# One program for the stick-breaking sums and the sparse heads, and a 640-key row block cut as 384 and 256 columns

### What does this kernel compute?

```python
h = rmsnorm(x, norm_g)                                  # x: 1024 x 2048
parts = h @ w_in                                        # q, k, v, gates of both groups, indexer
# group A: stick-breaking, 8 heads x 128
z = q @ k.T * scale                                     # strictly causal
w = exp(log_sigmoid(z) + reverse_cumsum(log_sigmoid(-z)))
o_sb = head_rmsnorm(w @ v) * silu(sb_gate)
# group B: sparse, 8 query heads on 2 kv heads
score = sum_i relu(q_idx_i @ k_idx.T) * w_idx_i         # 16 indexer heads
sel = top_k(score, 256)                                 # 32 rounds of 8
o_dsa = head_rmsnorm(softmax(q_d @ k_d[sel].T) @ v_d[sel]) * silu(dsa_gate)
out = rmsnorm(x + concat(o_sb, o_dsa) @ w_out)
```

### What was edited?

`attend` no longer opens a block of its own. It returns one program for each engine, and `project` calls these behind (and partly inside) its own; they share buffers that both stages now borrow (`Lent`), and the PSUM bank `acc_own`, in which the sums are read in place, without the copy to `stage`. Four units of `w_out` are loaded during chunks 10 to 13 and two split before the sums end. The first transposes and the second score now stand around the last `values`, which is in two halves. The output projection runs two units later against the heads than before. Two rounds of the top 256 that stood beside the projections move into the chunks. The 640-key block is done as 384 and 256 columns; the 256 are 128 from each half of the token tensor `y`.

```diff
-ROUNDS_AT = [1, 2, 3, 2, 3, 2, 3, 2, 3, 2, 1, 2, 2, 2, 0, 0]
-EARLY_ROUNDS = 2
-assert EARLY_ROUNDS + sum(ROUNDS_AT) == ROUNDS
+ROUNDS_AT = [1, 2, 3, 3, 3, 2, 3, 3, 3, 2, 1, 2, 2, 2, 0, 0]
+assert sum(ROUNDS_AT) == ROUNDS
...
+OUT_EARLY = 10
...
-ROUND_AT_PIECE = {ALONE_END + 2 + n_: n_ for n_ in range(EARLY_ROUNDS)}
...
+def spans_of(keys):
+
+
+    if keys == HALF + P:
+        return [(0, keys - 2 * P, 0), (keys - 2 * P, 2 * P, HALF)]
+    return [(s, min(HALF, keys - s), s) for s in range(0, keys, HALF)]
...
+        share, left, rstd = lent.share, lent.left, lent.rstd
+        raw = lent.raw + [share, left]
+        w_hi, w_lo = [[tile[:, r * PIECE:(r + 1) * PIECE] for r in range(SPLIT)] for tile in (lent.w_hi, lent.w_lo)]
+        w_hi += [tile[:] for tile in joint_hi]
...
+        def tokens_of(part, k, s, n):
+
+            half, at = divmod(s, HALF)
+            chunk = (y_hi, y_lo)[part][half][:, k, :]
+            if at + n <= HALF:
+                return chunk[:, at:at + n]
+            first = chunk[:, at:HALF]
+            between = y.shape[2] * KT * HALF - at
+            assert n == 2 * (HALF - at)
+            return bass.AP(first.tensor, first.offset, [first.ap[0], [between, 2], first.ap[1]])

         def is_ik(p):

...
+                if OUT_EARLY <= k < OUT_EARLY + OUT_RAW:
+                    load_out(k - OUT_EARLY)
...
+            load_rest()
...
+            nc.gpsimd.memset(head.half_power[:], -0.5).then_inc(head.power_set, 1)
+            sparse_heads.gpsimd(pool)
...
+            split_out, softmax, attend_rest = sparse_heads.scalar(act)
             for k in range(1, KT):
                 scale_sums(k - 1)
                 if k + 1 < KT:
                     split_x(k + 1)
+                if k == MARK_AT:
+                    act.wait_ge(piece_done, len(WP))
+                    split_out(0)
...
+            softmax(0)
+            split_out(1)
             scale_sums(KT - 1)
-            act.wait_ge(head.sc_read, 1)
-            softmax_of(nc, work[:], head, 0).then_inc(head.exped, 1)
-            act.wait_ge(valued, KT)
-            nc.scalar.activation(o_sb[:, 0:HALF], o[:, 0:HALF], ACT.Copy).then_inc(copied[0], 1)
+            attend_rest()
...
-                sums = acc[b % 2][:, 0:width]
+                sums = acc[b % 2]
...
+                for s, w, at in spans_of(width) if width == HALF + P else [(0, width, 0)]:
+                    ins = nc.vector.tensor_tensor(stage[:, s:s + w], sums[:, at:at + w], rstd[:, s:s + w], ALU.mult)
+                ins.then_inc(read_out, 1)
...
-                if p in ROUND_AT_PIECE:
-                    round_of_eight(ROUND_AT_PIECE[p])
...
+            split_out, attend_rest = sparse_heads.vector(dve)
...
-                before = EARLY_ROUNDS + sum(ROUNDS_AT[:k])
+                before = sum(ROUNDS_AT[:k])
                 for n in range(before, before + ROUNDS_AT[k]):
                     round_of_eight(n)
...
-            dve.wait_ge(head.scored, 1)
-            dve.wait_ge(bias_made, 1)
-            lowest_of(nc, work[:], sc, sel_bias, head, 0).then_inc(head.sc_read, 1)
-            dve.wait_ge(valued, KT)
-            nc.vector.tensor_copy(o_sb[:, HALF:SEQ], o[:, HALF:SEQ]).then_inc(copied[1], 1)
-            dve.wait_ge(copied[1], 1)
+            dve.wait_ge(piece_done, len(WP))
+            split_out(0)
+            attend_rest()
...
-                for s in range(0, keys, HALF) if only is None else [only * HALF]:
-                    toks, half = slice(0, min(HALF, keys - s)), s // HALF
-                    out = sums[:, s:s + toks.stop]
...
-                        continue
-                    nc.tensor.matmul(out, w_hi[r][:, cols], y_hi[half][:, k, toks], start=k == 0, stop=False)
-                    nc.tensor.matmul(out, w_hi[r][:, cols], y_lo[half][:, k, toks], start=False, stop=False)
-                    mm = nc.tensor.matmul(out, w_lo[r][:, cols], y_hi[half][:, k, toks], start=False, stop=k == KT - 1)
+                spans = spans_of(keys)
+                for s, n, at in spans if only is None else spans[only:only + 1]:
+                    out = sums[:, at:at + n]
+                    if n == 2 * P and s % HALF:
+                        out = out.rearrange("p (e n) -> p e n", e=2)
+                    high, low = tokens_of(0, k, s, n), tokens_of(1, k, s, n)
+                    nc.tensor.matmul(out, w_hi[r][:, cols], high, start=k == 0, stop=False)
+                    mm = nc.tensor.matmul(out, w_hi[r][:, cols], low, start=False, stop=is_ik(p) and k == KT - 1)
+                    if not is_ik(p):
+                        mm = nc.tensor.matmul(out, w_lo[r][:, cols], high, start=False, stop=k == KT - 1)
                 if last:
                     mm.then_inc(piece_done, 1)
...
+                turn, score, attend_rest = sparse_heads.tensor(pe)
+                for c in two:
+                    turn("v", 0, c)
+                score(1)
+                values(KT - 1, range(QUAD))
+                for c in two:
+                    turn("w", 0, c)
+                values(KT - 1, range(QUAD, SB_HEADS))
+                attend_rest()
...
+        def rest():
+            for u in range(OUT_RAW, OUT_RAW + OUT_LENT):
                 load_out(u)
+            sp.wait_ge(sums_valued, KT)
             sp.dma_start(v_t[1][:], proj[KV_BLKS - 1]).then_inc(v_in[1], 16)
+            for u in range(OUT_RAW + OUT_LENT, 2 * OUT_RAW):
+                load_out(u)
+            sp.wait_ge(gates.gated, 2)
             sp.dma_start(x2[:], a["x_own"]).then_inc(x_in, 16)
             sp.dma_start(final_g[:], a["final_g"].partition_broadcast(P)).then_inc(last_in, 16)
...
+        def rest():
+            act.wait_ge(half_valued, 1)
+            for p in SB_PASSES[:QUAD]:
                 square_sb(p)
             softmax(1)
-            for u in range(OUT_RAW):
-                split_out(u)
+            act.wait_ge(sums_valued, KT)
+            for p in SB_PASSES[QUAD:]:
+                square_sb(p)
             for t in range(1, DSA_HEADS + 1):
+                square(t - 1)
+                if t == 1:
+                    split_sb(0)
                 if t > 1:
                     split_out(2 * t)
+                if t + 1 < DSA_HEADS:
+                    softmax(t + 1)
+                if t == 1:
+                    split_out(2)
+                    split_out(3)
+                    split_k()
+                if t == 2:
+                    split_sb(1)
+                if t > 1:
+                    split_m(t - 2)
                     split_out(2 * t + 1)
-                    if t < DSA_HEADS:
-                        softmax(t)
-                if t == 1:
...
+        def rest():
+            dve.wait_ge(bias_made, 1)
+            lowest(0)
+            split_out(1)
             for c in two:
                 copy_turned("v", 0, c)
+            lowest(1)
+            invert(0)
+            for c in two:
+                copy_turned("w", 0, c)
+            dve.wait_ge(sb_squared, QUAD)
+            variance(batch(0))
+            dve.wait_ge(gates.gated, 2)
+            for p in SB_PASSES[:QUAD]:
+                mix_sb(p)
+            dve.wait_ge(sums_valued, KT)
             for t in range(1, DSA_HEADS + 1):
                 if t == ADD_AT:
                     dve.wait_ge(x_in, 16)
                     dve.wait_ge(wo_used, SB_UNITS)
-                    nc.vector.tensor_tensor(x2[:, 0:UNIT], acc[:].rearrange("p s n -> p (s n)"), x2[:, 0:UNIT],
-                                            ALU.add).then_inc(part_added, 1)
-                for c in two:
-                    copy_turned("w", t - 1, c)
-                invert(t - 1)
-                if t >= 2:
-                    mix(t - 2)
+                    nc.vector.tensor_tensor(x2[:, 0:UNIT], sb_sums, x2[:, 0:UNIT], ALU.add).then_inc(part_added, 1)
+                if t < DSA_HEADS:
+                    copy_turned("w", t, 0)
                 if t == 1:
                     dve.wait_ge(sb_squared, SB_HEADS)
-                    variance(slice(DSA_HEADS, PASSES))
+                    variance(batch(1))
+                dve.wait_ge(squared, t)
+                variance(slice(t - 1, t))
                 if t < DSA_HEADS:
-                    lowest(t)
+                    copy_turned("w", t, 1)
+                    invert(t)
+                if t > 1:
+                    split_out(2 * t)
+                mix(t - 1)
                 if t == 1:
-                    for p in SB_PASSES:
+                    split_sb(0)
+                if t + 1 < DSA_HEADS:
+                    lowest(t + 1)
+                if t == 1:
+                    for p in SB_PASSES[QUAD:]:
                         mix_sb(p)
-                    for u in two:
-                        split_out(u)
+                    split_out(2)
+                    split_out(3)
+                if t == 2:
+                    split_sb(1)
+                    split_k()
                 if t == VALUES_AT[1]:
...
+        def rest():
```

(220 more changed lines are left out.)

367 lines of the change are left out of this document (94 added, 273 removed).

### Where does the old version spend its time?

How to read it: one execution, slowest core, us unless ns; L and a number is a source line. 1 busy time by engine, 2 the same in 40 slices (tenths; PEclk the granted TensorE clock), 3 DMA queues, 4 the chain that set the end, 5 groups by cost and what they waited for, 6 DMA issues and landing times. The chain is left out here.

```text
span 655.1 us, 8761 instructions; the slowest of 8 cores (642.1 to 655.1 us)
## 1 busy us (share of the span) xinstructions
PE 614.5 (94%) x3285; PEld 520.7 (79%) x3285; DVE 463.0 (71%) x668; ACT 322.4 (49%) x500; POOL 57.9 (9%) x73
## 2 busy tenths in 40 slices
PE   6999999999999999998999989999999998699982
PEld 5888867877777778887888879888999997588861
DVE  3998396657777644636488677579988874688765
ACT  5966385666767641413356546322322325465552
POOL 2000010000000010031100000000220041001000
PEclk8999999999999999998999979999999999799997
DMA  7977699998999999593721363077353323935682
GB/s 232 270 221 199 201 246 305 277 300 253 290 299 294 288 243 289 199 272 114 222 102 32 99 203 130 0 249 257 130 193 129 129 74 97 319 131 179 177 283 68
DMA packets 42026, 130.88 MB, mean 200 GB/s; under 512 B 4592, under 2 KB 11392, under 8 KB 41472
## 3 DMA queue, kind: packets, MB, share of 16 engines
q1 hardware_dynamic: 37520, 115.69, 57.8%
q0 software_dynamic: 4176, 14.50, 6.4%
q10 hardware_dynamic: 288, 0.14, 0.1%
HBM read 117.00 MB, written 13.17 MB: 199 GB/s over the span
## 5 line engine op out<-in xcount | busy, mean ns | idle before, releaser
L1069 DVE TENSOR_TENSOR w_lo<-raw,w_hi 128x512 fp32r<-128x512 f32 x141 | 95.0, 689 | 55.3 <-ACT w_hi L824 54.8
L824 ACT ACTIVATE w_hi<-raw 128x512 fp32r<-128x512 f32 x141 | 87.6, 631 | 72.2 <-PE acc L1396 37.3
L1394 PE MATMUL acc<-y_hi,w_hi 128*128 128x512 f32 (+3 forms) x208 | 75.2, 361 | 1.6 <-DVE w_lo L1069 1.4
L1395 PE MATMUL acc<-y_lo,w_hi 128*128 128x512 f32 (+3 forms) x208 | 74.9, 360 | 0.0
L1396 PE MATMUL acc<-y_hi,w_lo 128*128 128x512 f32 (+3 forms) x208 | 74.8, 360 | 0.0
L1402 PE MATMUL acc_own<-w_hi,own_hi 128*128 128x512 f32 x160 | 64.9, 405 | 3.3 <-DVE w_lo L1069 3.3
L1572 PE MATMUL acc<-s_w_hi,s_x_hi 128*128 128x512 f32 (+1 forms) x192 | 67.0, 349 | 1.1 <-DVE s_x_lo L1268 1.1
L1574 PE MATMUL acc<-s_w_hi,s_x_lo 128*128 128x512 f32 (+1 forms) x192 | 66.6, 347 | 0.0
L1573 PE MATMUL acc<-s_w_lo,s_x_hi 128*128 128x512 f32 (+1 forms) x192 | 66.4, 346 | 0.0
L1403 PE MATMUL acc_own<-w_lo,own_hi 128*128 128x512 f32 x160 | 63.3, 395 | 0.0
L1404 PE MATMUL acc_own<-w_hi,own_lo 128*128 128x512 f32 x160 | 63.2, 395 | 0.0
(11 more groups left out here) (320 smaller groups left out, 1274.3 us busy)
## 6 DMA issues: line engine op xcount, KB each, us to landing
raw<-in_w_own SPq DMA_DIRECT2D x54, 512.0 KB, 7.0
a_wo_raw<-in_w_out SPq DMA_DIRECT2D x32, 512.0 KB, 4.9
raw<-in_w_fold SPq DMA_DIRECT2D x16, 512.0 KB, 6.5
s_x_raw<-in_x_nat SPq DMA_DIRECT2D x16, 512.0 KB, 3.8
s_v_raw<-in_w_sbv SPq DMA_DIRECT2D x16, 512.0 KB, 4.7
left<-in_w_own SPq DMA_DIRECT2D x15, 512.0 KB, 7.3
folded<-fold_out POOLq DMA_DIRECT2D x8, 768.0 KB, 6.7
raw<-folded SPq DMA_DIRECT2D x12, 512.0 KB, 6.8
```

Of the source, the lines that this page charges most:

```text
L824: nc.scalar.activation(w_hi[r][:, 0:width], src[:, cols], ACT.Copy).then_inc(hi_made, 1)
L1069: nc.vector.tensor_tensor(w_lo[r][:, 0:width], src[:, cols], w_hi[r][:, 0:width].bitcast(F32), ALU.subtract).then_inc(lo_made, 1)
L1394: nc.tensor.matmul(out, w_hi[r][:, cols], y_hi[half][:, k, toks], start=k == 0, stop=False)
L1395: nc.tensor.matmul(out, w_hi[r][:, cols], y_lo[half][:, k, toks], start=False, stop=False)
```

### What were the times without the change?

| | us |
|---|---|
| median of 2 runs | 654.78 (652.99 to 656.58) |
| the profiled execution, own time | 657.05 |
| its span, slowest core | 655.1 (cores 642.1 to 655.1) |
| TensorE busy | 614.5 (94%) |
| VectorE busy | 463.0 (71%) |
| ScalarE busy | 322.4 (49%) |

### Faster or slower?

Faster: a run takes 0.61% less time than it did.

The changed kernel takes 651.11 us (median of 27 runs) against 655.17 us of the kernel before (26 runs): a ratio of 0.9939, with a 95% interval of 0.9918 to 0.9959. That is 4 us faster, clear of the noise, and a third of the 12 us that were forecast. The profiled execution has a span of 648.8 us on its slowest core, core 4, which was the slowest before too (655.1).

The account below looks back on a forecast made before the run. TensorE was taken to bound the kernel, except at both ends and around the seam between sums and sparse heads. Terms: 7 + 2.5 + 4 - 1.5 = 12 us off 654.8, so 643 us, range 636 to 651.

Parts of the forecast that it names:

- The seam between the sums and the sparse heads: Where sums end and sparse heads begin: about 10 us of loss opened, 3 us of new waits, gain 7 us.
- The block of 640 keys: 384 columns in place of 512 save 58 ns, 256 for 128 cost 6 ns; 2.5 us over 48 pairs.
- The two rounds moved away from the projections: Beside the projections: TensorE's 2.89 us wait for split weights; without two 2.4 us rounds VectorE stays just ahead; gain 4 us.
- The rounds in the chunks: In the chunks: three rounds and a split take 8.6 us of VectorE against about 7.7 of TensorE; 1.5 us lost.
- The other side: VectorE behind in chunks, late x halves stopping TensorE, first heads waiting for copies behind splits: both together end about 657 us.
- the two small parts: The 640-key block's new column cut, forecast at 2.5 us, and two rounds moved from the projections, forecast at 4 us.
- the joining, the largest term: Where sums end and sparse heads begin: w_out units loaded and split ahead, work put around the last values; gain 7 us.

### Why was the prediction wrong?

It forecast 643 us from four terms, 12 us in all. The measured change is 4 us (651.11 us after, 655.17 before), and its terms, as medians over the cores of the stretch concerned, are these.

- *The seam between the sums and the sparse heads: 7 us won.* This is the step that failed. The stretch from the last sum to the last projection grew from 98.0 to 101.7 us. The prediction took TensorE's long wait there, for the split halves of the mixed heads, and the half clock behind it as a loss that early loads and splits of `w_out` would open, and set 3 us of new waits against it by guess. The wait was for the most part one for work that stood ahead in the queues, and not for loads. Before the change it was 4.5 us on four cores, where the split of the mixed heads stood behind four splits of `w_out` that waited for no load; late loads made it 5.9 to 6.4 us on the other four. The change rewrote the order in which ScalarE and VectorE serve the heads, and the prediction never walked that order through the first two passes. In it a 0.58 us split, whose input is ready, stands behind a softmax that waits for VectorE, and its VectorE half behind the same minimum. TensorE waits 5.6 us for them on all eight cores and runs at half clock behind it. With only this split moved ahead on both engines, the kernel took 646.5 us in place of 651.1 and the stretch 97.8 us.
- *The block of 640 keys: 2.5 us won.* Right. With 512 and 128 columns put back, the stretch of the rows is 3.5 us longer by the medians, and 2.5 on the cores that have no other wait in it. Reading 128 columns from each of two places cost nothing that shows: the matmuls of 256 columns have a mean of 280 ns, against 281 before.
- *The two rounds moved away from the projections: 4 us won.* Right. With them put back, the 3.0 us wait for split weights is back and the stretch is 4.9 us longer. Put back together, the two parts cost 7.3 us of the stretch, where 6.5 were forecast.
- *The rounds in the chunks: 1.5 us lost.* Too high. The prediction set 8.6 us of VectorE in a chunk with three rounds against 7.7 us of TensorE. A chunk takes TensorE 8.4 us, in both kernels, as the first matmuls of two chunks behind each other show (core 4 after), and VectorE, busy 9.76 of 10 us there, just keeps up:

```profile
426.16 0.47 PE L1602 MATMUL acc<-s_w_hi,s_x_hi 128*128 128x512 f32 x1
...
434.57 0.47 PE L1602 MATMUL acc<-s_w_hi,s_x_hi 128*128 128x512 f32 x1
...
430.00:440.00 10.00, 10.00 (x62) 8.97 (x61) 9.76 (x13) 2.06 (x2) 0.00 (x0) 1.00 0.95 296
```

TensorE's waits in all chunks sum to 0.6 us at the most on any core. With the two rounds put back beside the projections the stretch of the chunks is 133.2 us in place of 133.8, so 0.6 us is what they cost there, where 1.5 were forecast. Before, the waits in the chunks were 1.1 us in the median and up to 3.4 on one core, so the stretch even became 0.9 us shorter.

The other side that was named, first heads waiting for copies that now stand behind splits, is near to what happened, though what waited was a split, behind a softmax. It was named together with a loss in the chunks that did not come.

The main cause of the measured outcome: the gain comes from the two small parts, and the joining, the largest term, brought none that shows. With the joining alone the kernel took 655.65 us beside 656.02 before, a ratio of 0.9979 (0.9951 to 1.0007). What it could have won it gave back by the new order of the engines' queues, of which one misplaced split is 4.8 us.

What stays open: the other 6 us or so that the new order costs beside the old one, seen as waits and as a lower clock, which no run took away; the gain of early loads in the old order; and how the 4.8 us divide between ScalarE's half of the split and VectorE's.

### What carries over to other kernels?

When a change takes a cause off the path and also reorders the queues around it, cost the two apart: name for each engine the instruction that stands ahead of the one which the bottleneck needs, and what that one waits for in turn. A short instruction with its data ready should not stand behind one that waits for another engine. Before a wait is put down to a transfer, look at the cores one by one. Here the chain of one core led to a load, and four other cores had 4.5 of its 6.4 us with no load in the chain: that part came from the work ahead in the queue, and an earlier load by itself could not remove it.

### What did the runs show of the hardware?

Matmuls of fewer than 256 columns are hardly cheaper in these products of rounded f32 data with a new weight load each. Groups by shape in the kernel after, 300 to 405 us on core 4 (count | busy us, mean ns):

```profile
L1424 PE MATMUL acc<-y,w_hi 128*128 128x256 f32 x48 | 13.4, 279 | 0.0
...
L1424 PE MATMUL acc<-y,w_hi 128*128 128x512 f32 x32 | 12.6, 394 | 0.0
...
L1424 PE MATMUL acc<-y,w_hi 128*128 128x384 f32 x32 | 10.7, 334 | 0.0
...
L1424 PE MATMUL acc<-y,w_hi 128*128 128x128 f32 x16 | 4.4, 275 | 0.0
```

In the timeline matmuls of 128 columns start 0.11 us apart, of 256 0.12, of 384 0.17 and of 512 0.23. The Trainium skill, TensorE: Matmul & The Clock Gate, section "Back-to-back issue gap", gives 134 cycles for 128 columns and 262 for 256 as the gap of an isolated matmul. By these figures, an estimate, the cut into 384 and 256 would win next to nothing, since both cuts have 640 columns. The same section says that this gap under-counts at few columns where each matmul has a weight load. The trace agrees with that: 128 columns take nearly as long as 256. By the spacings the cut saves 0.05 us a pair, or 2.4 us over 48 pairs, of the 2.5 to 3.5 that were measured.

The granted clock fell to the lower of its two levels behind some waits of TensorE, and the length of the wait alone did not decide it. Behind 5.59 us of idle time the matmuls came at half speed (0.43 us apart), behind 0.97 us at full speed. But two waits of the same kind and nearly the same length, for split weights, differ. In the kernel before (core 4) the clock was 0.50 from 388 to 392 us, right behind 2.89 us of idle time. In the changed kernel with only the two rounds put back beside the projections (core 4) it stayed whole behind 2.98 us. And in the changed kernel with only the short split moved ahead (core 4) it fell behind 1.81 us, where TensorE had been busy for 2.18 of 4 us. Windows (length, busy us by engine, granted clock, DMA share, GB/s): of the kernel after, of the kernel before, then with the two rounds put back, then with the short split moved ahead, each on core 4:

```profile
380.00:390.00 10.00, 9.39 (x61) 8.97 (x60) 9.04 (x18) 7.32 (x17) 0.47 (x1) 1.00 0.66 232
560.00:570.00 10.00, 6.63 (x30) 6.07 (x31) 4.04 (x7) 3.30 (x7) 0.00 (x0) 0.66 0.96 337
```

```profile
388.00:392.00 4.00, 4.00 (x15) 3.90 (x15) 1.34 (x3) 0.73 (x3) 0.00 (x0) 0.50 0.12 44
```

```profile
376.41 0.55 PE L1594 MATMUL acc_own<-ident,s_v_raw 128*128 128x128 f32 x3 [2.98 <-DVE s_w_lo L1297]
376.00:386.00 10.00, 8.98 (x59) 8.64 (x60) 8.13 (x16) 5.89 (x13) 0.00 (x0) 1.00 0.41 118
```

```profile
554.00:558.00 4.00, 2.18 (x17) 1.71 (x16) 3.34 (x7) 2.06 (x4) 0.55 (x1) 1.00 0.94 370
558.00:562.00 4.00, 4.00 (x12) 3.11 (x12) 2.52 (x7) 0.35 (x1) 0.00 (x0) 0.57 0.90 262
```
